# Order of the expert-row gathers and who sums them, in a hybrid attention and PEER block on eight cores

### What does this kernel compute?

```python
h2 = modulate(rms_norm(x, norm2_g), shift2, scale2)        # (512, 2048) float32
# peer_ffn: idx, gate (tokens, 8 heads, 16 picks) by product keys, top-k and softmax
u = expert_down[ib]                                        # rows of 2048 floats
a = einsum('td,thkd->thk', hb, u)
act = gelu(a) * gb
vv = expert_up[ib]
out = einsum('thk,thkd->td', act, vv)
x = x + gate2 * out            # gate2 = silu(c) @ w_ada[:, 5*D:] + b_ada[5*D:]
```

### Which lines change?

The order of the gathers becomes 12 down rows, then by turns two or three up rows and four down, so that 33 up rows are asked for before the last down row and 31 after it. Eleven up rows (41, 43, ..., 61) in place of four are summed by VectorE after all dots; they land in the down rows' ring, each when the last down row of its buffer has been multiplied. The other 53 use the eight up slots in turn. There are nine groups of diagonal matrices in place of three. The `gate2` tiles come from a second input in which each pair of tiles lies as four blocks of 4 KB a partition, where it had been 16 KB in one run.

```diff
+LATE = FIRST["gate2_0"]
+QUARTER = TILE // 2
...
-LEAD = 3
-GATHERS = [("down", n) for n in range(PER * LEAD)]
-for _g in range(PICK_GROUPS):
-    GATHERS += [("up", PER * _g + n) for n in range(PER)]
-    if _g + LEAD < PICK_GROUPS:
-        GATHERS += [("down", PER * (_g + LEAD) + n) for n in range(PER)]
+FIRST_DOWN = 3 * PER
+GATE_AFTER = 3
+GATHERS, _ups = [("down", n) for n in range(FIRST_DOWN)], 0
+for _g in range(FIRST_DOWN // PER, PICK_GROUPS):
+    _more = 3 if _g % 2 else 2
+    GATHERS += [("up", n) for n in range(_ups, _ups + _more)]
+    GATHERS += [("down", PER * _g + n) for n in range(PER)]
+    _ups += _more
+GATHERS += [("up", n) for n in range(_ups, PICKS)]
...
-BY_VECTOR = [55, 57, 59, 61]
+BY_VECTOR = list(range(PICKS - 1 - 2 * DOWN_RING, PICKS - 1, 2))
...
+def up_slot(n):
+    return (tensor_done(n) - 1) % UP_RING, (tensor_done(n) - 1) // UP_RING
+def down_slot(n):
+    last = PICKS - DOWN_RING + BY_VECTOR.index(n)
+    return last % DOWN_RING, last
...
-        DIAGS = 3
+        DIAGS = len(diag_at)
...
+                        if n < LATE:
+                            sp.dma_start(slot_pair[n % RING // 2][:, :], stream[n // 2])\
+                              .then_inc(pair_landed[n % RING // 2], 16)
+                        else:
+                            sp.dma_start(slot_pair[n % RING // 2].rearrange("p (q n) -> p q n", n=QUARTER),
+                                         late[(n - LATE) // 2].rearrange("q p n -> p q n"))\
+                              .then_inc(pair_landed[n % RING // 2], 16)
...
-                        s = n % UP_RING
...
+                        if n in BY_VECTOR:
+                            s, last = down_slot(n)
+                            pool.wait_ge(dots_done, last + 1)
+                            row, landed = down_row[s], down_landed[s]
                         else:
-                            pool.wait_ge(tile_used, N_TILES - UP_RING + n + 1)
+                            s, turn = up_slot(n)
+                            if turn:
+                                pool.wait_ge(ups_done, tensor_done(n) - UP_RING)
+                            else:
+                                pool.wait_ge(tile_used, N_TILES - UP_RING + n + 1)
+                            row, landed = up_row[s], up_landed[s]
...
                 for i, n in enumerate(BY_VECTOR):
-                    s = n % UP_RING
+                    s, last = down_slot(n)
                     into = vector_sum if n == BY_VECTOR[-1] else h2_rows
-                    dve.wait_ge(up_landed[s], 16 * (n // UP_RING + 1))
+                    dve.wait_ge(down_landed[s], 16 * (last // DOWN_RING + 2))
```

More of the change, by code:

```diff
@@ L108, in tensor_done @@
     return sum(m <= n for m in BY_TENSOR)
-def vector_done(n):
-    return sum(m <= n for m in BY_VECTOR)
+def up_slot(n):
[3 more added lines that the diff above has]
+    return last % DOWN_RING, last
 FINAL = [(0, 0, BANK), (1, 0, BANK // 2), (1, BANK // 2, BANK)]
@@ L125, with build @@
 VEC_W = _n
-def build(nc, stream, vec_in, gate_in, x_rows, pool_w, keys_t, down, up, out):
+def build(nc, stream, late, vec_in, gate_in, x_rows, pool_w, keys_t, down, up, out):
     ctx = ExitStack()
@@ L219, in build @@
         home_last = at("home_last", [P, D], o + 42 * KB)
-        DIAGS = 3
-        diag = [at(f"diag{d}", [P, PER, T], o + (38 + d) * KB) for d in range(DIAGS)]
+        tail = o + 51 * KB + 512 + RING * 8 * KB
+        diag_at = [o + k * KB for k in (38, 39, 40, 50)] + [tail + k * KB for k in range(5)]
+        DIAGS = len(diag_at)
+        diag = [at(f"diag{d}", [P, PER, T], diag_at[d]) for d in range(DIAGS)]
         o += 51 * KB + 512
@@ L318, in tiles @@
                             sp.wait_ge(tile_used, n - RING + 2)
-                        sp.dma_start(slot_pair[n % RING // 2][:, :], stream[n // 2])\
-                          .then_inc(pair_landed[n % RING // 2], 16)
+                        if n < LATE:
[5 more added lines that the diff above has]
+                              .then_inc(pair_landed[n % RING // 2], 16)
                 sp.dma_start(vec[:, :], vec_in).then_inc(vec_landed, 16)
@@ L360, in _ @@
                     else:
-                        s = n % UP_RING
                         if n % PER == 0:
                             pool.wait_ge(ups_chosen, n // PER + 1)
[L364 to L367, removed]
-                        else:
-                            pool.wait_ge(tile_used, N_TILES - UP_RING + n + 1)
+                        if n in BY_VECTOR:
+                            s, last = down_slot(n)
+                            pool.wait_ge(dots_done, last + 1)
+                            row, landed = down_row[s], down_landed[s]
+                        else:
+                            s, turn = up_slot(n)
[4 more added lines that the diff above has]
+                            row, landed = up_row[s], up_landed[s]
                         pool.indirect_dma_start(
-                            up_row[s][:, :], None, up,
+                            row[:, :], None, up,
                             bass.IndirectOffsetOnAxis(ap=up_rows[:, n:n + 1], axis=0),
-                            bounds_check=N_EXPERTS - 1, oob_is_err=False).then_inc(up_landed[s], 16)
+                            bounds_check=N_EXPERTS - 1, oob_is_err=False).then_inc(landed, 16)
             @block.tensor
@@ L660, in _ @@
                         pe.wait_ge(diag_ready, n + PER)
-                    pe.wait_ge(up_landed[s], 16 * (n // UP_RING + 1))
+                    pe.wait_ge(up_landed[s], 16 * (turn + 1))
                     last = n == BY_TENSOR[-1]
@@ L793, in _ @@
                                        scale=acts[:, PER * k + n:PER * k + n + 1]).then_inc(diag_ready, 1)
-                    if k == DIAGS:
+                    if k == GATE_AFTER:
                         for g in range(2):
@@ L1051, in _ @@
                 for i, n in enumerate(BY_VECTOR):
-                    s = n % UP_RING
+                    s, last = down_slot(n)
                     into = vector_sum if n == BY_VECTOR[-1] else h2_rows
-                    dve.wait_ge(up_landed[s], 16 * (n // UP_RING + 1))
+                    dve.wait_ge(down_landed[s], 16 * (last // DOWN_RING + 2))
                     if i == 0:
-                        dve.tensor_scalar(into[:, :], up_row[s][:, :], acts[:, n:n + 1], None, ALU.mult)\
+                        dve.tensor_scalar(into[:, :], down_row[s][:, :], acts[:, n:n + 1], None, ALU.mult)\
                            .then_inc(sums_done, 1)
@@ L1059, in _ @@
                         dve.wait_ge(sums_done, i)
-                        dve.scalar_tensor_tensor(out=into[:, :], in0=up_row[s][:, :], scalar=acts[:, n:n + 1],
+                        dve.scalar_tensor_tensor(out=into[:, :], in0=down_row[s][:, :], scalar=acts[:, n:n + 1],
                                                  in1=h2_rows[:, :], op0=ALU.mult, op1=ALU.add)\
@@ L1110 @@
             part[:] = pair_tiles(w, off + int(g) * HALF, off + int(g) * HALF + BANK)
-    stream = np.ascontiguousarray(stream.reshape(N_TILES // 2, 2, P, TILE).transpose(0, 2, 1, 3)
-                                  .reshape(N_TILES // 2, P, 2 * TILE))
+    late = np.ascontiguousarray(stream[LATE:].reshape((N_TILES - LATE) // 2, 2, P, 2, QUARTER)
+                                .transpose(0, 1, 3, 2, 4).reshape(-1, 4, P, QUARTER))
+    stream = np.ascontiguousarray(stream[:LATE].reshape(LATE // 2, 2, P, TILE).transpose(0, 2, 1, 3)
+                                  .reshape(LATE // 2, P, 2 * TILE))
     bias = b_ada[0].reshape(6, D)
@@ L1146 @@
     down, up = np.ascontiguousarray(expert_down[0]), np.ascontiguousarray(expert_up[0])
-    shared = {"stream": stream, "gate_in": gate_rows, "pool_w": pool_w, "keys_t": keys_t, "down": down, "up": up}
+    shared = {"stream": stream, "late": late, "gate_in": gate_rows, "pool_w": pool_w, "keys_t": keys_t, "down": down, "up": up}
     rows = np.concatenate([np.zeros((T, D), f32), x[0]])
@@ L1155 @@
     args = [nc.dram_tensor(n, list(in_maps[0][n].shape), F32, kind="ExternalInput").ap()
-            for n in ("stream", "vec_in", "gate_in", "x_rows", "pool_w", "keys_t", "down", "up")]
+            for n in ("stream", "late", "vec_in", "gate_in", "x_rows", "pool_w", "keys_t", "down", "up")]
     out = nc.dram_tensor("out", [P, HALF], F32, kind="ExternalOutput").ap()
```

### What did one profiled run look like?

How to read it: one execution, slowest core, us unless ns; L and a number is a source line. 1 busy time by engine, 2 the same in 40 slices (tenths; PEclk the granted TensorE clock), 3 DMA queues, 4 the chain that set the end, 5 groups by cost and what they waited for, 6 DMA issues and landing times.

```text
span 850.3 us, 5768 instructions; the slowest of 8 cores (838.9 to 850.3 us)
## 1 busy us (share of the span) xinstructions
PE 628.6 (74%) x2328; PEld 209.7 (25%) x2328; DVE 230.4 (27%) x409; ACT 62.0 (7%) x155; POOL 127.1 (15%) x132
## 2 busy tenths in 40 slices
PE   2777778999977778777866786768856678566586
PEld 0222233344422222122211222222211122122122
DVE  1000010103000000000010000036738668757686
ACT  0110010011100000010000000101001111010010
POOL 0000000000000000000000000001334466645531
PEclk9897788888898787887779979997775778978799
DMA  8999999999999999999999999999999999999963
GB/s 264 321 333 326 337 337 341 338 339 336 338 338 338 339 338 341 341 339 345 338 335 341 340 335 337 342 339 335 342 333 334 329 315 308 336 328 315 311 238 118
DMA packets 33450, 275.91 MB, mean 325 GB/s; under 512 B 11818, under 2 KB 12074, under 8 KB 12338
## 3 DMA queue, kind: packets, MB, share of 16 engines
q1 hardware_dynamic: 14992, 207.63, 72.5%
q0 software_dynamic: 18432, 67.92, 24.1%
HBM read 341.32 MB, written 0.52 MB: 402 GB/s over the span
## 4 chain that ended last, share of the span: by engine, by line
DMA 72%; PE 22%; issue 3%; DVE 1%; POOL 0%; SPq 0%; ACT 0%; POOLq 0%; DVEq 0%
DMA slot_pair<-stream 51%; PE bank L387 13%; DMA slot_pair<-up,up_rows 12%; DMA home_keys<-down,expert 6%; PE bank L462 4%; PE bank L648 4%; DMA home_xr<-down,expert 2%; DVE products_b L1044 1%; PE h_rows L525 0%; POOL slot_pair L370 0%; PE h_rows L637 0%; PE h_rows L497 0%; SPq L319 0%; PE h_rows L484 0%; DVE x L1069 0%
## 5 line engine op out<-in xcount | busy, mean ns | idle before, releaser
L387 PE MATMUL bank<-slot_pair,cond_rep 128*64 128x512 f32 x768 | 224.7, 739 | 97.1 <-DMA slot_pair<-stream 97.0
L648 PE MATMUL bank<-slot_pair,diag 128*64 128x512 f32 x480 | 135.6, 727 | 65.7 <-DMA slot_pair<-up,up_rows 65.7
L387 PE MATMUL bank<-slot_pair,h_t 128*64 128x512 f32 x448 | 117.9, 682 | 28.0 <-DMA slot_pair<-stream 26.9
L387 PEld LDWEIGHTS bank<-slot_pair,cond_rep 128*64 128x64 f32 x768 | 61.9, 164 | 251.1 <-issue 140.8
L356 POOL DMA_INDIRECT home_xr<-down,expert x6 | 6.1, 1012 | 586.5 <-DVE expert L1018 584.2
L648 PEld LDWEIGHTS bank<-slot_pair,diag 128*64 128x64 f32 x480 | 44.9, 165 | 156.5 <-issue 152.6
L370 POOL DMA_INDIRECT slot_pair<-up,up_rows x64 | 63.2, 988 | 96.0 <-PE bank L648 54.6
L387 PEld LDWEIGHTS bank<-slot_pair,h_t 128*64 128x64 f32 x448 | 35.2, 153 | 105.5 <-issue 75.1
L827 DVE TENSOR_TENSOR small<-h_rows,vec 128x8 f32<-128x8 f32 x8 | 1.0, 165 | 175.1 <-PE h_rows L406 175.1
L387 PE MATMUL bank<-slot_pair,m_t 128*64 128x512 f32 x128 | 37.4, 741 | 10.3 <-DMA slot_pair<-stream 10.3
L462 PE MATMUL bank<-slot_pair,h_t 128*128 128x512 f32 x64 | 33.9, 701 | 1.4 <-DMA slot_pair<-stream 1.4
(11 more groups left out here) (179 smaller groups left out, 355.0 us busy)
## 6 DMA issues: line engine op xcount, KB each, us to landing
slot_pair<-stream SPq DMA_DIRECT2D x97, 2048.0 KB, 32.8
xr<-x_rows SPq DMA_DIRECT2D x1, 1024.0 KB, 15.4
pool_wt<-pool_w SPq DMA_DIRECT2D x1, 1024.0 KB, 35.7
keys<-keys_t SPq DMA_DIRECT2D x1, 1024.0 KB, 33.6
slot_pair<-up,up_rows POOLq DMA_INDIRECT x64, 21.1
vec<-vec_in SPq DMA_DIRECT2D x1, 488.5 KB, 5.9
slot_pair<-down,expert POOLq DMA_INDIRECT x22, 24.3
out<-x SPq DMA_DIRECT2D x1, 256.0 KB, 2.1
```

The costliest lines, as they stand in the source:

```text
L387: mm = pe.matmul(bank[b][h * T:(h + 1) * T, :], lhs(cc), w[:, c, h, :], start=(cc == 0 and not opened), stop=(cc == 2 * count - 1))
L648: mm = pe.matmul(bank[g][h * T:(h + 1) * T, :], lhs, rows[:, h * BANK:(h + 1) * BANK], start=first, stop=last)
```

### How long did it take before?

| | before |
|---|---|
| time, median of 3 runs | 852.45 us (852.37 to 853.29) |
| profiled execution | 852.06 us |
| span of its slowest core (5), and of all cores | 850.3 us; 838.9 to 850.3 us |
| TensorE, VectorE, GpSimd busy | 628.6, 230.4, 127.1 us |
| DMA, mean over the span | 325 GB/s |
| stream's queue, gathers' queue | 207.63 MB, 67.92 MB |

### What was expected?

Transfers bound the kernel until about 800 us, then a chain: dots ending near 802 to 812 us, eleven sums (25 us) to about 833, and some 9 for TensorE's last rows, output and store give 842 us, range 833 to 851.

### Did it help?

Run time went up by 0.8%.

The changed kernel took 859.28 us (median of 9 runs, 856.91 to 861.58) beside 852.41 us (850.31 to 854.55) for the kernel before: a ratio of 1.008 (95% interval 1.0065 to 1.0095), 6.9 us slower. The profiled execution took 861.28 us; its slowest core, 7, spans 859.5 us.

A forecast was written before the change was run, and what follows sets the result against it.

The forecast's parts named there:

- the shorter runs of the second gate's weights: Gate tiles in the stream: shorter runs touch only the last 8 MB beyond 600 us and were counted as nothing.
- the price of the end: Behind the last dot: eleven VectorE sums at 2.28 us, 25 us, to about 833; TensorE's last rows, output and store some 9.
- early rows get past the stream: Stream beyond 600 us: the weights' shorter runs let early down rows past it, counted as nothing.
- 802 to 812 us: End of the dots: nineteen more up rows left for later, 10 MB, 30 us at 325 GB/s; dots end 20 to 30 us earlier.
- The forecast by bytes: From 600 us on: 75 MB without holes end at about 826 us, the kernel near 835 us.
- 821.36 us: End of the kernel before: last down row lands then, with three products of 2.2 us, a gelu and a choice of rows behind.
- The named danger: At the end: dots end barely earlier, seven extra sums cost 16 us, some hidden, about 860 us; slower had chance 0.09.

### Why was the prediction wrong?

842 us was forecast, 859.3 came. Two steps failed. One counted the shorter runs of the second gate's weights as nothing, because they concern only the last 8 MB of the stream: they made the kernel slower than before. The other is the price of the end, the time behind the last dot (the last product of a down row with `h2`): it used up what the new order gains. With the runs of 16 KB put back and the new order kept, called the order alone here, the kernel measured 1.0022 of the kernel before; of 852.4 us that would be 854.3 us, an estimate. So of the 17.3 us between forecast and measurement some 12 belong to the end and some 5 to the runs.

**The short runs are the main cause of the loss.** Alone, in the kernel before, runs of 4 KB made it 13.5 us slower (858.8 beside 845.2 us, on another chip). Under the new order, on that chip and with TensorE's late products halved in both kernels, they cost 6.4 us (853.0 beside 846.7 us), most of the measured loss of 6.9 us; the order alone, at 1.0022, accounts for some 2 us. They don't make the transfers slower: from 620 to 640 us the DMA of core 7 moved 331 GB/s in the changed kernel and 337 GB/s before. They change who gets the engines. Queues of core 7 from 600 to 620 us (packets, MB, share), the kernel before, then the changed one:

```profile
q1 hardware_dynamic: 324, 4.74, 70.1%
q0 software_dynamic: 330, 1.83, 30.1%
```

```profile
q1 hardware_dynamic: 943, 3.75, 54.5%
q0 software_dynamic: 714, 2.81, 43.7%
```

With packets of 16 KB the stream (q1) had 70% of the engines' time beside the gathers (q0), with packets of 4 KB 54.5%. The Trainium skill, "DMA: Bandwidth & Descriptors", section "Queues, rings and completion order", says that each DMA engine takes turns between its queues packet by packet. The trace agrees in the counts: 324 against 330, and in the changed kernel from 620 to 640 us 760 against 775. The 943 against 714 above come from 5 us, 605 to 610 us, in which the gathers had 95 packets to the stream's 296; in the next two stretches of 5 us it is 157 to 156 and 233 to 237. At one for one, a queue with smaller packets gets fewer bytes. The page's packet holds several descriptors, while the profile counts each run and each row, and small packets under 512 B too (142 of the 330), so how many of these make a turn the counts don't tell.

So the gate's tiles came later. The last 16 of its products on core 7, the kernel before, then the changed one (start, us, what; in brackets the idle time before and who ended it):

```profile
640.27 3.65 PE L387 MATMUL bank<-slot_pair,cond_rep 128*64 128x512 f32 x16 [1.46 <-DMA slot_pair<-stream]
666.68 5.49 PE L413 MATMUL bank<-slot_pair,cond_rep 128*64 128x512 f32 x16 [9.88 <-DMA slot_pair<-late]
```

The first up rows land in slots that these tiles hold; GpSimd, which issues in one order, stood 34.6 us in front of those slots, with down rows behind them that had free buffers, and the DMA ran dry by 5.6 us between 640 and 680 us. All eight cores of the changed kernel have 28 to 36 us of this wait; with the order alone seven cores have at most 0.3 us of it, and core 7 16.0 us. That early rows get past the stream had been named as harmless; it was the harm.

**The dots did end earlier, as forecast.** 802 to 812 us was forecast. In the changed kernel the last dot is read at 801 to 814 us on the eight cores, and with the order alone at 795 to 804 us, against 819 to 830 us before. The lines of core 7 for the kernel before, the changed one and the order alone (the last number before the shape is the start of the last read):

```profile
L1044 DVE DVE_READ_ACCUMULATOR2_ANT dots<- x64: 80/83/84, 615.2 to 827.0; 128x1 f32 x64
L1070 DVE DVE_READ_ACCUMULATOR2_ANT dots<- x64: 80/83/83, 610.0 to 812.6; 128x1 f32 x64
L1069 DVE DVE_READ_ACCUMULATOR2_ANT dots<- x64: 81/83/84, 612.9 to 803.8; 128x1 f32 x64
```

**The end was mis-sized.** It was priced as the eleven up rows that VectorE sums, 25 us, and some 9 us for the rest, 34 us; the issues of the 31 gathers behind the last dot had no term. With the order alone, core 7 needs 44 us from its last dot (803.8 us) to its end (847.6 us), where the kernel before needed 19 us (827.0 to 846.3 us, on another chip): the dots' 23 us go into a 25 us longer end, and the order alone measures 1.0022 of the kernel before. Three cuts, each on top of the one before, made to the order alone, show what paces it. Half of TensorE's late products left out: 846.7 against 847.0 us. Seven of the sums left out too: a ratio of 1.000 after 1.0018, intervals that overlap. The gathers of these seven rows left out too: 0.9918, 6.9 us less. So the sums that the forecast counted don't hold the end there, and the gathers do. GpSimd issues one in 1.26 us (0.99 us busy, 0.27 us between), 39 us for 31. Whether these issues or the rows' transfers set the pace is not shown: the DMA share there is 0.88 to 0.95, a late gather lands after 8.1 us where an early one took 6.1 us, and the cut takes out both. With the order alone GpSimd began the 31 at 779.1 us and ended at 832.5 us; the 14 us beyond the 39 are waits, some 12 us of them for TensorE to free one of eight slots, since rows 33 to 40 all go there (the line counts the 0.27 us between two issues with each of its five waits):

```profile
POOL slot_pair L395 <- PE bank L673: 13.7, 5, 7.5
...
POOL slot_pair L395 <- DVE up_rows L1061: 2.2, 1, 2.2
```

The DMA's hole between 780 and 810 us (shares 0.65 and 0.60) lies in the same time. The idle time of the old end was thus moved and not filled. The forecast by bytes, 835 us, took for granted that the requests come as fast as the rows; its 75 MB end at 831 us at the 325 GB/s of the same paragraph, and not at 826. The forecast also read 821.36 us as the landing of the last down row, with three products behind it; that row was the first of the last four, and four products follow. The sum does not rest on that.

**The named danger was another one.** The way to slower was put down to dots that end barely earlier and to sums laid bare behind them, 860 us. The number is close, by chance: the dots were early, and leaving out seven sums gained next to nothing.

**What stays open.** Why the short runs cost 13.5 us under the old order and 6.4 us under the new is not settled. The hole differs: from 640 to 680 us the DMA share, as a mean of the eight cores, is 0.77 with the short runs under the old order, 0.91 in the changed kernel, and 0.97 in the kernel before and with the order alone, so some 8 and 2.5 us more are idle. The old order has four up rows in front of the next down rows and the new one two or three, which may be the reason; no run changes that alone. Whether the pace at the end is GpSimd's or the transfers' is open too, as said. On the first chip TensorE was busy without a gap for 44.5 us at the end of core 7, at a clock of 0.81 from 820 to 851 us; how much of the loss there is TensorE's was not tried on that chip. It is not needed for a late end: core 3, at a clock of 1.00 in those stretches, ended at 858.2 us beside 859.5 us. Its chain ends with three of VectorE's sums, from 842.8 to 850.1 us, so on that core the sums have a part that the cuts, made on other chips, do not measure.

### What carries over to other kernels?

Where two queues share the DMA engines, the length of the runs can act as a priority, as it did here: before shortening one queue's runs, ask which buffers its data hold and who waits for those buffers in an in-order list. When work is moved behind the last step of a chain, price it on every engine that has to handle it, the one that issues the gathers too (here 1.26 us a gather), and on the slots that it goes through; the costliest arithmetic need not be the limit. The holes in the DMA share lay here where GpSimd waited for slots; another order fills such a hole only if the issuing engine is free to ask for the rows.

### What was not expected of the hardware?

The packets of the two queues came nearly one for one where both had work, whatever their size: 324 to 330 in 20 us with runs of 16 KB beside rows of 8 KB, and with runs of 4 KB, in the changed kernel from 620 to 640 us:

```profile
q0 software_dynamic: 775, 3.60, 52.4%
q1 hardware_dynamic: 760, 3.01, 46.6%
```

With less to do on TensorE, the rest of its work became slower. With the order alone it was busy 10.00 and 9.69 of 10 us from 810 to 830 us on core 7 and its granted clock was 1.00, the level of 2.4 GHz. With half of the late products left out it was busy 6.69 and 6.63 us on core 7, and the clock 0.66, a mean between 1.2 and 2.4 GHz:

```profile
810.00:820.00 10.00, 6.69 (x16) 1.14 (x16) 8.93 (x4) 0.00 (x0) 7.84 (x9) 0.66 0.94 300
820.00:830.00 10.00, 6.63 (x18) 1.13 (x16) 9.43 (x5) 0.00 (x0) 7.75 (x8) 0.66 0.96 315
```

All eight cores show it: 1.00 in both stretches with the order alone, 0.50 to 0.93 with half left out. A full load is not enough for 1.00, however: in the changed kernel core 7 was busy 10.00 of 10 us at 0.72 and 0.81. The last products in the chain of core 7, first with half left out, then with the order alone:

```profile
834.13 6.63 PE bank L673 x16
837.86 4.54 PE bank L673 x20
```

So that cut understates TensorE's part of the end, by an estimate of some 2 us.
